# Decoder layer on 8 cores: input tiles side by side, late buffers freed by twos, output chunks inside the score loop

## What was changed

It does four things. (1) The first four x tiles are made side by side: all four take k tiles 0 to 3, then 4 to 7, and so on. For it the first four `w_x` chunks are laid out in DRAM by quarters of k and not by tiles, the order of ScalarE's and VectorE's splitting follows, and the first two q chunks and the sums of squares come before the last quarter. (2) High and low parts of the split x lie interleaved by k tile in one buffer, so that a `late` slot (one chunk) covers two k tiles: slots are free after score steps 2, 4, 6, 8, 10, 12 and `weighted` steps 14 and 16. (3) The rows of the residual (512 KB) have their own place, free once the attention weights are split, and are loaded behind the first chunk of `weights_slot`, where before they waited for the last `weighted` step, with SyncE's queue behind them. (4) The recurrence's output chunks 8 and 9 are consumed inside the score loop, behind steps 12 and 14, and chunks 10 to 15 after it; odd transposes from step 11 on use bank 7. The number of matmuls and bytes is the same.

```diff
@@ -73,13 +73,10 @@
             plan.append((kind, n))
             due[kind, n] = start + each * (m + 1)
-    use("wx", [0], 12, 1)
-    use("xT", [0], 31, 1)
-    use("wx", [1], 19, 1)
-    use("xT", [1, 2, 3], 30, 4)
-    use("wx", [2], 36, 1)
-    use("wx", [3], 46, 1)
-    use("q", [0, 1], 50, 1.8)
+    for n, (split, summed) in enumerate(((15, 24), (24, 33), (34, 39), (45, 42))):
+        use("wx", [n], split, 1)
+        use("xT", [n], summed, 1)
+    use("q", [0, 1], 44, 1.8)
     use("gates", [0], 146.5, 1)
     use("wx", [4], 62, 1)
     use("q", [2, 3], 69, 1.8)
@@ -96,7 +93,9 @@
     Z_START, U_START = 160, 223
     use("k", range(4, 6), Z_START + 5.5, 2)
     use("k", range(6, 8), Z_START + 19, 2)
-    use("out", range(8, 14), Z_START + 45.5, 1.75)
+    for n, kt in enumerate((12, 14)):
+        use("out", [8 + n], Z_START + 5 + 2.5 * kt, 1)
+    use("out", range(10, 14), Z_START + 49.0, 1.75)
     use("out", range(14, 16), Z_START + 58, 1.75)
     use("xn", [0], U_START + 2, 1)
     use("xn", [1], U_START + 12, 1)
...
@@ -165,16 +164,15 @@
         ring = sb("ring", [P, RING, CHUNK])
         with ExitStack() as mix:
-            act_hi = sb("act_hi", [P, KT, SEQ], F32R, mix)
-            act_lo = sb("act_lo", [P, KT, SEQ], F32R, mix)
+            act = sb("act", [P, KT, 2, SEQ], F32R, mix)
             wx_hi = sb("wx_hi", [P, 4, CHUNK // 4], F32R, mix)
             wx_lo = sb("wx_lo", [P, 4, CHUNK // 4], F32R, mix)
         late = sb("late", [P, 8, CHUNK])
         wide = sb("wide", [P, 2, HH, NC])
-        xn_buffers = [t[:, 12:16, :].rearrange("p (u h) (b n) -> p u h b n", h=2, b=TB)[:, u, :, :, :]
-                      for t in (act_hi, act_lo) for u in range(2)]
-        xn_hi, xn_lo = ([t[:, part, :, :] for t in xn_buffers] for part in range(2))
+        act_hi, act_lo = act[:, :, 0, :], act[:, :, 1, :]
+        xn_hi, xn_lo = ([act[:, 12 + u, part, :].rearrange("p (b n) -> p b n", b=TB) for u in range(4)]
+                        for part in range(2))
         with ExitStack() as first:
             square = sb("square", [P, 2, CHUNK], stack=first)
@@ -191,6 +189,7 @@
         with ExitStack() as att:
             z_sb = sb("z_sb", [P, SC], stack=att)
             soft = sb("soft", [P, SC], stack=att)
+            sb("gap", [P, 2 * P], stack=att)
             with ExitStack() as weights:
                 soft_hi = sb("soft_hi", [P, SC], F32R, weights)
                 soft_lo = sb("soft_lo", [P, SC], F32R, weights)
...
@@ -201,12 +200,12 @@
         with ExitStack() as tail:
             with ExitStack() as over_weights:
                 weights_slot = sb("weights_slot", [P, CHUNK], stack=over_weights)
+                resid = sb("resid", [P, 2 * NC], stack=over_weights)
+
+                mixed = sb("mixed", [P, 2 * NC], stack=over_weights)
+                gained = sb("gained", [P, 2 * NC], stack=over_weights)
                 h_sb = sb("h_sb", [P, 2, 4, OWN], stack=over_weights)
                 silu_sb = sb("silu_sb", [P, 4, OWN], stack=over_weights)
-
-                resid = sb("resid", [P, 2 * NC], stack=over_weights)
-                mixed = sb("mixed", [P, 2 * NC], stack=over_weights)
-                gained = sb("gained", [P, 2 * NC], stack=over_weights)
                 gain_rows = sb("gain_rows", [16, 2 * P], stack=over_weights)
         scratch = yT[:, :, :].rearrange("p k n -> p (k n)")
...
@@ -319,9 +318,8 @@
         first_free, free_at = {}, [0.0] * RING
         for n in range(8):
-            u = n % 4
-            first_free[RING + n] = (z_step, 4 * (u + 1)) if u < 3 else (u_made, 14 if n == 3 else 16)
-            free_at.append(Z_START + (12.5, 26, 35)[u] if u < 3 else U_START + (43 if n == 3 else 49.5))
+            first_free[RING + n] = (z_step, 2 * (n + 1)) if n < 6 else (u_made, 2 * (n + 1))
+            free_at.append(Z_START + (3.5, 12.5, 17.5, 26, 30.5, 35)[n] if n < 6 else U_START + (43, 49.5)[n - 6])
         for n in range(2):
             first_free[RING + 8 + n] = (wide_turned, 4 * (n + 3))
             free_at.append(Z_START + 31 + 9.5 * n)
@@ -331,7 +329,7 @@
         for key in plan:
             kind, n = key
             if kind in ("wx", "xT", "xn", "k", "gates"):
-                freed[key] = {"wx": (wx_split, 6 if n == 0 else 4 * n + 4), "xT": (sum_sq_made, 4 * (n + 1)), "xn": (xn_split, 4 * n + 4),
+                freed[key] = {"wx": (wx_split, 4 * n + 4), "xT": (sum_sq_made, 4 * (n + 1)), "xn": (xn_split, 4 * n + 4),
                               "k": (wide_made, 2 * (n + 1)), "gates": (gates_ready, HEADS)}[kind]
             else:
                 used += 1
...
@@ -342,6 +340,8 @@
             before[key] = freed[holder[s]] if s in holder else first_free.get(s)
             holder[s], free_at[s] = key, due[key]
+        RESID_AFTER = next(key for key in plan if place[key][0] == len(slots) - 1)
+
         def chunk(*key):
             return slots[place[key][0]]
...
         def wx_quarter(h):
-            return chunk("wx", h // 4)[:, h % 4 * (CHUNK // 4):(h % 4 + 1) * (CHUNK // 4)]
+            n, q = divmod(h, 4)
+            i, at = (q, n) if n < 4 else (n, q)
+            return chunk("wx", i)[:, at * (CHUNK // 4):(at + 1) * (CHUNK // 4)]
         def xn_chunk(kt):
             return chunk("xn", kt // 4).rearrange("p (b n) -> p b n", b=TB)[:, :, kt % 4 * P:(kt % 4 + 1) * P]
-        SPLIT_ORDER = [0, 1, 4, 5, 2, 3, 6, 7] + list(range(8, 4 * HEADS))
-        USE_ORDER = [0, 4, 1, 5, 2, 3, 6, 7] + list(range(8, 4 * HEADS))
-        wx_place = {h: m for m, h in enumerate(SPLIT_ORDER[:4])}
-        for m, h in enumerate(SPLIT_ORDER[4:]):
-            wx_place[h] = wx_place[USE_ORDER[m]]
+        QUARTERS = [4 * n + q for q in range(4) for n in range(4)] + list(range(16, 4 * HEADS))
+        wx_turn = {h: m for m, h in enumerate(QUARTERS)}
+
+        def wide_bank(kt):
+            return bank[3 if kt % 2 == 0 else 6 if kt < 11 else 7]
         def unit_bank(unit):
             return bank[(0, 1, 2, 7)[unit] if unit < 4 else 4 + unit % 2]
...
@@ -396,9 +398,9 @@
                     sp.dma_start(slots[s][:, half:], src[:, half:]).then_inc(loaded[s], 16)
                 else:
                     sp.dma_start(slots[s], src).then_inc(loaded[s], 16)
-                if key == ("gu", 12):
-
-                    sp.wait_ge(u_made, KT)
+                if key == RESID_AFTER:
+
+                    sp.wait_ge(weight_split, TB)
                     sp.dma_start(resid[:, :], x_own).then_inc(tail_loaded, 16)
                     sp.wait_ge(lru_done, HEADS)
                     sp.dma_start(gain_rows[:, :], row_gains).then_inc(tail_loaded, 16)
...
@@ -420,12 +422,12 @@
             def x_tile(n, kts):
                 for kt in kts:
-                    if n < 2:
+                    if n == 0:
                         pe.wait_ge(xT_split, kt + 1)
                     h, cols = 4 * n + kt // 4, slice(kt % 4 * P, (kt % 4 + 1) * P)
                     if kt % 4 == 0:
-                        pe.wait_ge(wx_split, SPLIT_ORDER.index(h) + 1)
-                    mm = products(bank[n % 4], (wx_hi[:, wx_place[h], cols], wx_lo[:, wx_place[h], cols]),
+                        pe.wait_ge(wx_split, wx_turn[h] + 1)
+                    mm = products(bank[n % 4], (wx_hi[:, wx_turn[h] % 4, cols], wx_lo[:, wx_turn[h] % 4, cols]),
                                   (act_hi[:, kt, :], act_lo[:, kt, :]), kt == 0, kt == KT - 1)
                     if kt % 4 == 3:
                         mm.then_inc(x_quarter, 1)
...
@@ -512,7 +514,7 @@
                     pe.wait_ge(wide_out_d, 2 * (dc + 1))
                 if kt >= 2:
                     pe.wait_ge(wq_split, kt - 1)
-                ps = bank[3 + kt % 2 * 3]
+                ps = wide_bank(kt)
                 for hh in range(HH):
                     mm = pe.transpose(ps[:, hh * P:(hh + 1) * P], wide[:, dc % 2, hh, k * P:(k + 1) * P],
                                       ident[:, :])
...
@@ -602,13 +604,16 @@
             pe.wait_ge(consts_ready, 1)
-            for q, n in ((0, 0), (0, 1), (1, 0), (1, 1), (2, 0), (3, 0), (2, 1), (3, 1)):
-                x_tile(n, range(4 * q, 4 * q + 4))
-            later_tile(2)
-            input_sums()
+            for q in range(3):
+                for n in range(4):
+                    x_tile(n, range(4 * q, 4 * q + 4))
             pe.wait_ge(own_made, 1)
             own_rows("q", bank[6], range(2))
-            later_tile(3, row_scales)
+            input_sums()
+            for n in range(4):
+                x_tile(n, range(12, KT))
+                if n == 0:
+                    row_scales()
             gates(0)
             own_rows("q", bank[6], range(2, 4))
             gates(1)
@@ -636,6 +641,9 @@
             queries_wide(0)
             gates(7)
             pe.wait_ge(g_scaled, 1)
+            def lru_rows_out(n):
+                rows_out("out", yT[:, n, :], n, bank[5:7], n == HEADS, n == 2 * HEADS - 1)
+
             turn_wide(0)
             for kt in range(KT):
```

(117 more changed lines are left out.)

## What the kernel has to compute

```python
# x (1, 512, 2048) fp32; 8 attention heads of 128; 8 recurrence blocks of 128; D_FF 5632
hn = rmsnorm(x, pre_mix_norm)
q, k, v, x_lru, g_lru = split(hn @ w_in)                  # each 1024 wide
z = q @ k.T / sqrt(128)                                   # per head, strictly causal
w = exp(log_sigmoid(z) + suffix sums of log_sigmoid(-z))  # stick breaking
y_attn = w @ v
xc = causal_depthwise_conv(x_lru, conv_w, conv_b)         # width 4
r, i = sigmoid(block_diag(xc, w_rgate)), sigmoid(block_diag(xc, w_igate))
a = exp(8 * r * log_sigmoid(lru_lambda))
h = scan(a, sqrt(1 - a * a) * i * xc)                     # over 512 positions
y_lru = h * gelu(g_lru)
m = concat(rmsnorm(y_attn), rmsnorm(y_lru)) @ w_out
x = x + rmsnorm(m, post_mix_norm)
f = (silu(rmsnorm(x) @ w_gate) * (rmsnorm(x) @ w_up)) @ w_down
out = x + rmsnorm(f, post_ffn_norm)
```

## Baseline

| | before |
|---|---|
| median of 3 runs | 656.61 us |
| the profiled execution's own time | 657.61 us |
| its span on the slowest core, core 4 (cores: 647.7 to 655.9) | 655.9 us |
| PE busy / PE weight loads / DVE / ACT | 562.3 / 273.1 / 170.5 / 169.1 us |
| moved by DMA | 208.12 MB, mean 317 GB/s over the span |
| the queue of all the chunks (q1), share of 16 DMA engines | 94.7% |
| median from issue to landing, w_in_ffn into the ring | 33.1 us |
| the same, w_out_rows into the ring | 10.3 us |

### Its profile

How to read it: one execution, slowest core, us unless ns; L and a number is a source line. 1 busy time by engine, 2 the same in 40 slices (tenths; PEclk the granted TensorE clock), 3 DMA queues, 4 the chain that set the end, 5 groups by cost and what they waited for, 6 DMA issues and landing times.

```text
span 655.9 us, 6328 instructions; the slowest of 8 cores (647.7 to 655.9 us)
## 1 busy us (share of the span) xinstructions
PE 562.3 (86%) x2660; PEld 273.1 (42%) x2660; DVE 170.5 (26%) x289; ACT 169.1 (26%) x248; POOL 2.6 (0%) x13
## 2 busy tenths in 40 slices
PE   1999999999999999999999999996666665676664
PEld 1886666555786688633333333331111111121111
DVE  2795797634534722013100000000000000000002
ACT  3762988645526643302000000000000000000002
POOL 1000000000000000000000000000000000000000
PEclk9999999999999999988888888889999999999998
DMA  8999955899999999999999999999999999999992
GB/s 250 342 342 341 330 168 160 259 328 301 334 309 334 343 343 335 301 330 344 340 349 342 327 349 338 347 345 331 338 344 345 341 333 341 340 343 348 336 330 92
DMA packets 29437, 208.12 MB, mean 317 GB/s; under 512 B 3664, under 2 KB 3680, under 8 KB 4320
## 3 DMA queue, kind: packets, MB, share of 16 engines
q1 hardware_dynamic: 28976, 207.65, 94.7%
q10 hardware_dynamic: 432, 0.06, 0.1%
HBM read 207.17 MB, written 0.52 MB: 317 GB/s over the span
## 4 chain that ended last, share of the span: by engine, by line
PE 63%; DMA 32%; ACT 3%; DVE 2%; issue 0%; SPq 0%; DVEq 0%; ACTq 0%
PE z_ps L684 16%; DMA ring<-w_in_ffn 15%; DMA late<-w_in_ffn 10%; PE bank L582 8%; DMA late<-w_down 5%; PE z_ps L416 5%; PE z_ps L418 5%; PE z_ps L417 5%; PE bank L478 4%; PE bank L416 3%; PE bank L418 3%; PE bank L417 3%; PE bank L571 2%; PE bank L465 2%; PE bank L502 2%; DMA ring<-xT 2%
## 5 line engine op out<-in xcount | busy, mean ns | idle before, releaser
L684 PE MATMUL z_ps<-ring,own 128*64 128x512 f32 x352 | 90.9, 651 | 25.0 <-DMA ring<-w_in_ffn 25.0
L684 PE MATMUL z_ps<-late,own 128*64 128x512 f32 x256 | 67.4, 669 | 12.6 <-DMA late<-w_in_ffn 12.6
L582 PE MATMUL bank<-ring,h_sb 128*64 128x512 f32 x208 | 53.1, 640 | 19.5 <-DMA ring<-w_down 18.5
L684 PEld LDWEIGHTS z_ps<-ring,own 128*64 128x64 f32 x352 | 24.8, 145 | 84.2 <-issue 52.0
L416 PE MATMUL z_ps<-act_hi,wx_hi 128*128 128x512 f32 x96 | 39.6, 413 | 13.2 <-DVE act_lo L1027 13.2
L995 ACT ACTIVATE silu_sb<-z_ps 128x256 f32<-128x256 f32 x6 | 2.3, 383 | 171.5 <-PE z_ps L485 171.5
L995 ACT ACTIVATE silu_sb<-bank 128x256 f32<-128x256 f32 x5 | 1.9, 383 | 156.5 <-PE bank L485 156.5
L684 PEld LDWEIGHTS z_ps<-late,own 128*64 128x64 f32 x256 | 18.5, 148 | 56.0 <-issue 34.4
L418 PE MATMUL z_ps<-act_hi,wx_lo 128*128 128x512 f32 x96 | 38.1, 397 | 0.0
L417 PE MATMUL z_ps<-act_lo,wx_hi 128*128 128x512 f32 x96 | 38.1, 397 | 0.0
L582 PEld LDWEIGHTS bank<-ring,h_sb 128*64 128x64 f32 x208 | 14.6, 144 | 56.2 <-issue 31.1
(11 more groups left out here) (239 smaller groups left out, 762.5 us busy)
## 6 DMA issues: line engine op xcount, KB each, us to landing
ring<-w_in_ffn SPq DMA_DIRECT2D x45, 1024.0 KB, 33.1
late<-w_in_ffn SPq DMA_DIRECT2D x32, 1024.0 KB, 32.4
ring<-w_down SPq DMA_DIRECT2D x26, 1024.0 KB, 33.1
ring<-w_out_rows SPq DMA_DIRECT2D x15, 1024.0 KB, 10.3
late<-w_down SPq DMA_DIRECT2D x12, 1024.0 KB, 32.9
ring<-w_x SPq DMA_DIRECT2D x8, 1024.0 KB, 21.6
ring<-w_q SPq DMA_DIRECT2D x8, 1024.0 KB, 23.1
ring<-w_g SPq DMA_DIRECT2D x8, 1024.0 KB, 10.1
```

What stands on the lines that cost most here:

```text
L582: mm = pe.matmul(banks[c // 2][hp * OWN:(hp + 1) * OWN, :], lhs, chunk(kind, n)[:, c * NC:(c + 1) * NC], start=first, stop=last)
L684: mm = pe.matmul(ps[hp * OWN:(hp + 1) * OWN, :], lhs[:, kt, :], chunk("gu", 8 * i + n)[:, at:at + NC], start=first and kt == 0, stop=last ...
```

## On the chip

The kernel needs nearly the same time, 0.42% more.

The changed kernel takes 659.69 us (median of 11 runs, 657.97 to 663.22), the kernel before beside it 657.45 us (11 runs). The ratio is 1.0042, 95% interval 1.0026 to 1.0058: slower by about 2.8 us, well clear of zero though under half a percent. The medians lie only 2.2 us apart; the ratio goes by the executions in the fast state, which average 659.9 and 657.2 us, and so leaves out one of 699.13 us before the change. The forecast, 657.2 us against 656.61, amounted to no measurable change.

A forecast was written before the change was run, and what follows sets the result against it. The DMA stream was taken to set the end. +3.5 us of PE delay, less about 3 that fills or hides it, gave +0.6, hence 657.2 us, no measurable change; range 653.8 to 660.0.

The forecast's parts named there:

- What bounds the kernel: Whole kernel: the DMA stream sets the end, so time is lost or won only where the DMA engines run dry.
- The four x tiles side by side: Start of the kernel: they don't move the first DMA loss at 87 to 90 and 102 to 105 us: 0.
- Late slots freed two k tiles at a time, and two ring slots freed early: Under the scores: they fill the thin DMA spots at 186 to 192 us, worth about 1.5 us.
- The price on PE: Score loop and softmax: two output chunks make PE leave the softmax chain 3.5 us later, v's slots too: +3.5 us.
- The step that failed: After the scores: less about 3 us that fills or hides the +3.5 us delay, leaving +0.6 us.
- the residual's load no longer blocking SyncE's queue: Queue until 270.27 us before: a v slot freed at 268.1 us is used at once, about 2 us won.
- the 1.5 us of transfer moved elsewhere: Residual's load: 1.5 us of transfer moves to where the stream isn't short of slots.
- The prediction's strongest way to slower: DMA without slack at 264 to 280 us: the 3.5 us pass on whole, 660.0 us; chance of slower 0.36.

## Review

### Why the prediction was wrong

The main cause of the measured outcome, 2.8 us slower (ratio 1.0042, 1.0026 to 1.0058), is the move of two output chunks of the recurrence into the score loop. Done alone on the old kernel it gave a ratio of 1.0069 (1.0041 to 1.0097); the change without it gave 0.9984 (0.9964 to 1.0003); with four chunks in the loop it was 1.0083 (1.0063 to 1.0103).

1. What bounds the kernel. The forecast had the DMA stream (the loads of all the weights, in one order on SyncE's queue) set the end, so that time is lost only where it moves less than it can. Right: summed over the stages up to 321 us the changed kernel had fallen behind by as many bytes as a full stream moves in 3.0 us. In the same two executions the mean span of the cores grew by 3.0 us; over all executions 2.8 us were measured. The Trainium skill, "DMA: Bandwidth & Descriptors", section "Where 436 GB/s comes from", puts the limit of one core's share of HBM at about 358 GB/s; the trace's steady stages show 340 GB/s, close below it.

2. The four x tiles side by side: forecast 0. Borne out: up to 126 us the stream moved 273.4 GB/s before and 273.1 after, and on core 4 it stood still at 87 to 90 and at 102 to 105 us in both.

3. Late slots freed two k tiles at a time, and two ring slots freed early: forecast 1.5 us won in the thin spot under the scores. Right: 180 to 204 us went from 317.0 to 339.6 GB/s, worth 1.6 us, and 126 to 180 us brought 0.6 more. These parts weren't run one by one.

4. The price on PE: forecast 3.5 us of delay with as much new idle time. The idle time was right, 3.39 us before the suffix matmuls; the delay was too small. Two chunks took 2 x 1.94 us, and the scores ended 4.2 us later. From the end of the scores to the first suffix matmul it was 10.5 us both with four chunks behind the scores and, in the run with four in the loop, with two: the softmax chain of ScalarE and VectorE doesn't shorten with PE's work. Then came a second cost that the forecast lacked. PE had stood for 3.39 us, and the suffix took 4.4 us in place of 3.0: its 256-column matmuls lay 0.21 us apart, the 1.2 GHz level, and from 222 us on 0.12 us, the 2.4 GHz level, as all through before. The mean granted clock at 220 to 225 us was 0.79. PE reached the v chunks 5.1 us later on core 4, 4.2 of it from the later scores and 0.9 from what followed. The Trainium skill, "TensorE: Matmul & The Clock Gate", section "What's actually happening", says that the throttled state is the default and that activity releases it; the trace agrees with its 0.21 us behind the 3.39 us wait and 0.12 us later on.

5. The step that failed: that about 3 us would fill or hide the delay. It was made of the 1.5 us of the thin spot, which came, and of about 2 us for the residual's load no longer blocking SyncE's queue, which didn't show. (The two add to 3.5 and not to 3, and the 1.5 us of transfer moved elsewhere was given no clear place in the sum.) The residual did go early, at 228.7 us in place of 270.3. But by then the queue stood before other slots: output chunks 14 and 15 lie behind the late suffix, so the first FFN chunk was issued at 227.1 us and not at 221.5, and the v slots followed about 5 us late. From 266 to 276 us, where the 2 us were to be won, the stream moved 294.1 GB/s before and 295.1 after. Over 204 to 321 us it moved 319.9 GB/s where it had moved 334.6: 5.1 us, about the whole of PE's delay. So the forecast's +3.5 - 1.5 - about 1.5 was in fact +5.1 - 2.1 - 0. What the early residual is worth by itself no run shows.

6. The rival that came nearest. The prediction's strongest way to slower was that the delay passes on whole, for 660.0 us. Its mechanism is what happened, but that its time lies so near the measured 659.7 is in part luck: it took 3.5 us and nothing won, where 5.1 were lost and 2.1 won. It also looked for the loss at 264 to 280 us, where the stream was thin. The loss fell at 221 to 266 us, where the stream had been nearly full: 1.9 us at 221 to 231, 2.0 at 231 to 261 and 1.3 at 261 to 266.

7. What the gap's place costs. With all remaining output chunks taken ahead of the suffix the wait before the suffix was gone, and the ratio stayed at 1.0050 (1.0029 to 1.0072): PE then waited 1.67 us behind the suffix instead. The scores' later end explains 4.9 of the 5.4 us by which v came late there. With PE's order put back and the new places in the plan kept, PE was early again and the ratio was 1.0017 (1.0003 to 1.0032); SyncE's queue then stood for 11 us before one slot.

What stays open: whether the other three parts are a gain. Together they gave 0.9984, an interval that reaches 1.0003, and they weren't taken apart.

### What to carry to other kernels

Work of one engine that stands before the start of a chain on other engines delays the chain by its full length; work that fills the wait behind that start is free as long as the wait lasts. Look up which side of the start a piece of work lies on before moving it, however early it would free a buffer. In a stream that is bounded by slots, ask at each place where all slots are held what a delay of the consumer does. A full rate there is no sign of slack: here the stream ran at 338 to 344 GB/s at 221 to 261 us, and lost most of its 5.1 us just there. Where a static plan places loads by the times at which slots come free, it must follow the consumer's order: with the order put back and the plan left, SyncE's queue stood for 11 us and the stream lost 3.6 us.

### What the runs showed of the hardware

- The same kernel, the one before, took 657.45, 664.56 and 675.99 us on three chips. On the slowest one the granted clock of the change without the moved chunks was 0.89 on core 7 over the first 222 us, and its scores ended at 222.57 us; on the first chip the scores of the kernel before ended at 204.3 us at a clock of 1.00 (core 4).
- In the profiled run before, core 4 had a granted clock of 0.81 through the first part of the FFN, and after the change core 3 had 1.00 there; from 321 to 640 us the stream moved 340 GB/s on the one and 341 on the other. So in the FFN, where PE waits for chunks, the lower clock didn't slow the stream. In the softmax stage, where the stream waits for PE's slots, the slow clock made the suffix 1.4 us longer.
- A full stream moved 340 GB/s. On core 4 of the kernel before, two 3 us windows at 186 to 192 us moved 268 and 265 GB/s at a DMA share of 1.03 and 0.92, and those from 264 to 279 us 281 to 309 GB/s at 0.97 to 1.01. The share of busy time alone doesn't show a thin stream; the rate beside it does. Chunks issued at 180 to 195 and at 250 to 264 us landed 8 to 13 us after their issue, those issued at 206 to 250 us, where the stream was full, 13 to 16 us. Whether the short queue is what makes it thin isn't shown.
